# Two-layer decoder trunk on one core: the last expert's last weights in another order, and the last embedding gate by halves of its inner dimension

**Trace summary.** One profiled execution on the slowest core, in us unless ns is written; L12 is line 12 of the kernel. 1 busy time (PEld: TensorE's weight loads), 2 busy tenths in 40 slices (PEclk: granted clock), 3 DMA queues, 4 the chain that ended last, 5 costly groups with the idle time before them and its releaser, 6 DMA issues.

```text
span 1857.0 us, 27271 instructions
## 1 busy us (share of the span) xinstructions
PE 1825.9 (98%) x8934; PEld 1525.7 (82%) x8934; DVE 1472.1 (79%) x1689; ACT 1246.2 (67%) x1565; POOL 129.9 (7%) x200
## 2 busy tenths in 40 slices
PE   8999999999999999999999999999999999999996
PEld 7888888888888888887888888888888888888875
DVE  5555776665676556777999999999999999999996
ACT  5555655444456555656778787787888878878874
POOL 1300000000002100001200101001010010010000
PEclk9999999999999999999999999999999999999998
DMA  8543245555546543247999999999999999999981
GB/s 331 209 168 129 92 142 193 184 192 190 184 174 231 204 157 109 99 151 279 382 373 376 390 365 388 380 370 391 368 384 383 368 392 365 388 384 352 419 351 57
DMA packets 74033, 512.57 MB, mean 276 GB/s; under 512 B 8256, under 2 KB 8256, under 8 KB 14064
## 3 DMA queue, kind: packets, MB, share of 16 engines
q1 hardware_dynamic: 69232, 494.76, 69.3%
q0 software_dynamic: 4736, 16.95, 3.2%
HBM read 502.76 MB, written 8.91 MB: 276 GB/s over the span
## 4 chain that ended last, share of the span: by engine, by line
PE 94%; DVE 2%; issue 2%; ACT 1%; POOL 1%; DMA 0%; POOLq 0%; ACTq 0%; DVEq 0%; SPq 0%
PE ps L1694 28%; PE ps L1695 28%; PE ps L1701 28%; PE ps L1870 2%; PE ps L2117 1%; PE ps L1852 1%; PE ps L1827 1%; PE ps L1803 1%; PE ps L1813 1%; PE ps L1712 1%; PE ps L1737 1%; DVE lo L1100 0%; PE ps L1714 0%; PE ps L1718 0%; PE ps L1863 0%
## 5 line engine op out<-in xcount | busy, mean ns | idle before, releaser
L1100 DVE TENSOR_TENSOR lo<-raw,hi 128x1024 fp32r<-128x1024 f32 (+1 forms) x940 | 1100.3, 1211 | 191.7 <-ACT hi L667 189.5
L667 ACT ACTIVATE hi<-raw 128x1024 fp32r<-128x1024 f32 (+1 forms) x940 | 968.8, 1050 | 325.9 <-PE ps L1701 309.2
L1694 PE MATMUL ps<-hi,hs_hi 128*128 128x512 f32 x896 | 356.2, 398 | 0.0
L1695 PE MATMUL ps<-hi,hs_lo 128*128 128x512 f32 x896 | 349.8, 390 | 0.0
L1694 PE MATMUL ps<-hi,hT_hi 128*128 128x512 f32 x768 | 307.2, 400 | 2.5 <-DVE hT_lo L1152 1.1
L1695 PE MATMUL ps<-hi,hT_lo 128*128 128x512 f32 x768 | 300.6, 391 | 0.0
L1701 PE MATMUL ps<-lo,hs_hi 128*128 128x512 f32 x896 | 277.0, 390 | 1.1 <-DVE lo L1100 1.1
L1701 PE MATMUL ps<-lo,hT_hi 128*128 128x512 f32 x768 | 205.8, 390 | 0.0
L1701 PEld LDWEIGHTS ps<-lo,hs_hi 128*128 128x128 f32 x896 | 168.4, 188 | 37.7 <-DVE lo L1100 1.5
L1694 PEld LDWEIGHTS ps<-hi,hs_hi 128*128 128x128 f32 x896 | 168.8, 188 | 33.4
L1695 PEld LDWEIGHTS ps<-hi,hs_lo 128*128 128x128 f32 x896 | 168.9, 189 | 33.2
(11 more groups left out here) (312 smaller groups left out, 1712.4 us busy)
## 6 DMA issues: line engine op xcount, KB each, us to landing
raw<-in_stream SPq DMA_DIRECT2D x468, 1024.0 KB, 5.2
ybuf<-xs POOLq DMA_DIRECT2D x2, 1024.0 KB, 5.5
xs<-in_x SPq DMA_DIRECT2D x2, 512.0 KB, 5.9
gain<-in_ffn_norm POOLq DMA_DIRECT2D x2, 512.0 KB, 7.5
gain<-in_ple_norm POOLq DMA_DIRECT2D x2, 512.0 KB, 6.8
hbuf<-hnf POOLq DMA_DIRECT2D x1, 1024.0 KB, 5.1
xs<-ybuf POOLq DMA_DIRECT2D x1, 1024.0 KB, 12.2
out_x<-hnat SPq DMA_DIRECT2D x4, 256.0 KB, 2.3
```

The lines of the kernel that those rows point to most:

```text
L667: a.activation(dst, src, ACT.Copy).then_inc(hi_done, 1)
L1100: v.tensor_tensor(dst, src, h, ALU.subtract).then_inc(lo_done, 1)
L1694: pe.matmul(o, ah, wh[:, kk, :], start=(first and kk == 0), stop=False)
L1695: pe.matmul(o, al, wh[:, kk, :], start=False, stop=False)
```

**Starting point.**

| | before |
|---|---|
| median of 3 runs | 1858.26 us (1857.97 to 1860.01) |
| the profiled execution, its own time | 1858.86 us |
| its span in the trace | 1857.0 us |
| TensorE busy share of the span | 98% |
| VectorE, ScalarE busy share | 79%, 67% |
| VectorE `lo` of one unit, mean | 1211 ns |
| ScalarE `hi` of one unit, mean | 1050 ns |
| granted TensorE clock, mean | 0.994 |

**Task.**

```python
for i in range(2):                    # x is 256 x 1024, float32
    ...                               # attention branches; layer 0 has a dense SwiGLU
    h = rms_norm(x, ffn_norm[i])
    out = zeros_like(h)               # layer 1: 8 experts, each 1024 -> 3584 -> 1024, top 2 of 8
    for e in range(8):
        out += gates[..., e:e+1] * ((silu(h @ w_gate[e]) * (h @ w_up[e])) @ w_down[e])
    x = x + out
    h = rms_norm(x, ple_norm[i])
    x = x + sigmoid(h @ ple_w_gate[i]) * (p[i] @ ple_w_proj[i])
return rms_norm(x, final_norm)
```

**Modification.** Ahead of it, the last step of the last expert is gate (4 units), up (4), then down columns 0 to 511 of steps 6 and 7 (4 units) and down columns 512 to 1023 of both (4 units). The activations of the last step get tiles of their own (`eaT2_hi`, `eaT2_lo`). The add-back of columns 0 to 511 comes between the last two pairs of down units, and the turns of the first half of `x` come before the add-back of the second half. The embedding gate first takes inner rows 0 to 511 for all output columns (columns 0 to 511 in two units, then 512 to 767 and 768 to 1023 in one unit each, with matmuls 256 columns wide), then inner rows 512 to 1023 in the same order. Sigmoid, multiplication, addition and mean square follow in three parts (512, 256 and 256 columns). ScalarE splits units further ahead of the turned activations. The building of the selection matrix of a possible further pass moves to an earlier step. The last scale of columns 512 to 1023 takes its gain in the same instruction, from `x`. The stream in HBM is laid out in the new order.

```diff
+        LAST_TURN = (0, 1, 4, 5)
+        GATE_PARTS = ((0, CH, (0, 1)), (CH, 256, (2, 6)), (CH + 256, 256, (3, 7)))
+        def last_groups(dst):
+            return ([dst[:, 4 * h:4 * h + 4, P * t:P * t + P] for h, t in groups],
+                    [ps[:, j, :].rearrange("p (k q) -> p k q", q=P) for j in LAST_TURN])
...
+            def last_round(h, base):
+                his, banks = last_groups(hT_hi)
+                for t in range(T):
+                    a.wait_ge(x_turned, base + (t + 1))
+                    a.activation(his[2 * h + t], banks[2 * h + t], ACT.Copy).then_inc(x_hi, 1)
+            def ple_part(j, u, dyn):
+                y, (c0, w, banks) = layers[1], GATE_PARTS[j]
+                done(u, dyn)
+                scale_ready(y.n3)
+                for t in range(T):
+                    a.activation(psg[:, t, c0:c0 + w], ps[:, banks[t], 0:w], ACT.Sigmoid, scale=col(y.n3, t)).then_inc(y.pev_act, 1)
+            def square_part(j):
+                c0, w, _ = GATE_PARTS[j]
+                for t in range(T):
+                    a.wait_ge(layers[1].padd, 2 * j + t + 1)
+                    a.activation(junk[:, 2 * (j % 2) + t, 0:w], xs[:, t, c0:c0 + w], ACT.Square,
+                                 accum_out=ss[:, 2 * j + t:2 * j + t + 1]).then_inc(nfin.sq, 1)
...
-                for f in range(2, NF):
+                for f in range(2, NF - 1):
                     step(bl + 20 + 12 * (f - 2), dq, rq, q * (NF * NE) + (el * NF + f), sel_t=(f == 2))
-                cur[0] = bl + 80
-                split_to(bl + 81, dq, rq)
-                a.wait_ge(e_tr, q * (NF * NE) + NE * NF)
+                ub, chl = bl + 68, q * (NF * NE) + (NE * NF - 1)
+                cur[0] = ub
+                split_to(ub + 5, dq, rq)
+                a.wait_ge(e_tr, chl)
                 a.activation(eaT_hi[:], ps[:, 6, :].rearrange("p (k s) -> p k s", s=P), ACT.Copy).then_inc(e_hi, 1)
-                split_to(bl + 84, dq, rq)
-                y_round(0, bl + 81, dq)
-                y_round(1, bl + 83, dq)
+                split_to(ub + 7, dq, rq)
+                a.wait_ge(e_actd, chl + 1)
+                done(ub + 3, dq)
+                a.activation(e_sig[:], ps[:, 0, :], ACT.Sigmoid).then_inc(e_sigd, 1)
+                split_to(ub + 12, dq, rq)
+                a.wait_ge(e_tr, chl + 1)
+                a.activation(eaT2_hi[:], ps[:, 6, :].rearrange("p (k s) -> p k s", s=P), ACT.Copy).then_inc(e_hi, 1)
+                split_to(ub + 15, dq, rq)
+                y_round(0, ub + 11, dq)
+                split_to(ub + 16, dq, rq)
+                y_round(1, ub + 15, dq)
+                last_round(0, q * T)
             dyn, de = (npv - 1) * (UPE * NE), (npv - 1) * (16 * 7 * NE)
             n3, g0 = layers[1].n3, PLG0[1]
             kw = dict(dyn=dyn, de=de)
             cur[0] = g0
-            split_to(g0 + 3, **kw)
-            hT_round(n3, 0)
+            split_to(g0 + 4, **kw)
             square(n3, 0)
-            hT_round(n3, 1)
+            last_round(1, npv * T)
+            split_to(g0 + 7, **kw)
             square(n3, 1)
-            split_to(g0 + 7, **kw)
-            ple_gate(1, 0, dyn)
             split_to(g0 + 8, **kw)
-            square(nfin, 0, layers[1].padd)
-            ple_gate(1, 1, dyn)
-            square(nfin, 1, layers[1].padd)
+            ple_part(0, g0 + 5, dyn)
+            square_part(0)
+            ple_part(1, g0 + 6, dyn)
+            square_part(1)
+            ple_part(2, g0 + 7, dyn)
+            square_part(2)
             scale_ready(nfin)
+            a.wait_ge(x_gained, T)
...
-                for f in range(2, NF):
+                for f in range(2, NF - 1):
                     step(bl + 20 + 12 * (f - 2), dq, q * (NF * NE) + (el * NF + f))
-                cur[0] = bl + 80
-                split_to(bl + 81, dq)
-                v.wait_ge(e_hi, q * (NF * NE) + NE * NF)
+                    if f == 3:
+                        v.wait_ge(e_st, q + 1)
+                        v.tensor_scalar(slot[:], slot[:], -float(P), None, ALU.add).then_inc(r_msk, 1)
+                        v.wait_ge(r_msk, q + 2)
+                        build(0)
+                ub, chl = bl + 68, q * (NF * NE) + (NE * NF - 1)
+                cur[0] = ub
+                split_to(ub + 5, dq)
+                v.wait_ge(e_hi, chl)
                 v.tensor_tensor(eaT_lo[:], ps[:, 6, :].rearrange("p (k s) -> p k s", s=P), eaT_hi[:],
                                 ALU.subtract).then_inc(e_lo, 1)
-                split_to(bl + 83, dq)
-                v.wait_ge(e_st, q + 1)
-                v.tensor_scalar(slot[:], slot[:], -float(P), None, ALU.add).then_inc(r_msk, 1)
-                v.wait_ge(r_msk, q + 2)
-                build(0)
-                split_to(bl + 84, dq)
+                split_to(ub + 8, dq)
+                gate_up(chl)
+                split_to(ub + 10, dq)
+                up(chl, ub + 7, dq)
+                split_to(ub + 11, dq)
+                v.wait_ge(e_hi, chl + 1)
+                v.tensor_tensor(eaT2_lo[:], ps[:, 6, :].rearrange("p (k s) -> p k s", s=P), eaT2_hi[:],
+                                ALU.subtract).then_inc(e_lo, 1)
+                split_to(ub + 14, dq)
                 y_rest(0)
-                y_rest(1)
+                split_to(ub + 16, dq)
                 v.wait_ge(x_back, q * 16 + 16)
-                for c in range(2):
+                def last_rest(h, base):
+                    his, (los, banks) = last_groups(hT_hi)[0], last_groups(hT_lo)
+                    for t in range(T):
+                        v.wait_ge(x_hi, base + (t + 1))
+                        v.tensor_tensor(los[2 * h + t], banks[2 * h + t], his[2 * h + t], ALU.subtract).then_inc(x_lo, 1)
+                def add_rows(c):
                     v.wait_ge(e_scat, q * 2 + (c + 1))
                     for t in range(T):
                         m = xs[:, t, CH * c:CH * c + CH]
                         ins = v.tensor_tensor(m, m, ps[:, 2 + 4 * t + c, :], ALU.add)
                     ins.then_inc(e_xadd, 1)
-                    if c == 0:
-                        v.wait_ge(e_xadd, q * 2 + 3)
-                        gain_ready(layers[1].n3)
-                        for t in range(T):
-                            v.tensor_tensor(hnat[:, t, 0:CH], xs[:, t, 0:CH], gain[:, 0:CH], ALU.mult).then_inc(e_hn, 1)
+                add_rows(0)
+                v.wait_ge(e_xadd, q * 2 + 3)
+                gain_ready(layers[1].n3)
+                for t in range(T):
+                    v.tensor_tensor(hnat[:, t, 0:CH], xs[:, t, 0:CH], gain[:, 0:CH], ALU.mult).then_inc(e_hn, 1)
+                y_rest(1)
+                last_rest(0, q * T)
+                add_rows(1)
             dyn = (npv - 1) * (UPE * NE)
             n3, g0 = layers[1].n3, PLG0[1]
             cur[0] = g0
             v.sem_inc(n3.hn, 2)
             v.wait_ge(e_xadd, npv * 2 + 2)
+            split_to(g0 + 1, dyn)
             for j in range(2, 4):
                 x_gain(n3, j)
-            split_to(g0 + 1, dyn)
-            hT_rest(n3, 0)
-            split_to(g0 + 3, dyn)
-            hT_rest(n3, 1)
+            split_to(g0 + 4, dyn)
+            last_rest(1, npv * T)
+            split_to(g0 + 7, dyn)
             mean_square(n3)
-            split_to(g0 + 7, dyn)
+            split_to(g0 + 8, dyn)
             v.wait_ge(x_kept, npv * 16)
-            ple_gate(1, 0, nfin)
-            split_to(g0 + 8, dyn)
-            ple_gate(1, 1, nfin)
-            mean_square(nfin)
+            gain_ready(nfin)
+            def ple_part(j):
+                y, (c0, w, _) = layers[1], GATE_PARTS[j]
+                c = min(j, 1)
+                v.wait_ge(y.pout, 2 * c + 2)
+                for t in range(T):
+                    m, xm = psg[:, t, c0:c0 + w], xs[:, t, c0:c0 + w]
+                    v.wait_ge(y.pev_act, 2 * j + t + 1)
+                    v.tensor_tensor(m, m, pp[c][:, t, c0 - CH * c:c0 - CH * c + w], ALU.mult).then_inc(y.pev_vec, 1)
+                for t in range(T):
+                    m, xm = psg[:, t, c0:c0 + w], xs[:, t, c0:c0 + w]
+                    v.wait_ge(y.pev_vec, 2 * j + t + 1)
+                    v.tensor_tensor(xm, xm, m, ALU.add).then_inc(y.padd, 1)
+            def last_gain(t):
+                v.tensor_tensor(hnat[:, t, 0:CH], xs[:, t, 0:CH], gain[:, 0:CH], ALU.mult).then_inc(x_gained, 1)
+            ple_part(0)
+            ple_part(1)
+            v.wait_ge(layers[1].padd, 2)
+            last_gain(0)
+            v.wait_ge(nfin.sq, nfin.g + 2)
+            link(v.tensor_scalar(part[:], ss[:, 0:2], 1.0 / D, EPS, ALU.mult, ALU.add))
+            v.wait_ge(nfin.sq, nfin.g + 4)
+            link(v.scalar_tensor_tensor(out=part[:], in0=ss[:, 2:4], scalar=1.0 / D, in1=part[:], op0=ALU.mult, op1=ALU.add))
+            ple_part(2)
+            last_gain(1)
+            v.wait_ge(nfin.sq, nfin.g + 6)
+            v.scalar_tensor_tensor(out=ms[:, 0:2], in0=ss[:, 4:6], scalar=1.0 / D, in1=part[:],
```

(90 more changed lines are left out.)

**After the run.** Change in run time: -0.42%.

| | before | after |
|---|---|---|
| median of 6 runs each | 1858.60 us (1857.97 to 1860.18) | 1851.13 us (1850.06 to 1851.78) |
| ratio after / before, 95% interval | | 0.9958 (0.9949 to 0.9968) |
| profiled execution, its own time / span | 1858.86 / 1857.0 us | 1851.78 / 1850.0 us |
| TensorE busy share | 98% | 99% |
| granted TensorE clock, mean | 0.994 | 0.995 |

The change made the kernel 7.5 us faster. Both kernels turn the activations of the last step but one behind the second gate unit of the last step, with the same work ahead of it and the same work behind it, so this turn is a common mark.

A forecast was written before the change was run, and what follows sets the result against it. The prediction took a chain of dependences, not TensorE's throughput, to bound the kernel where the change acts. Waits gave 6.3 us and the end 0.9 us, 7.2 us together: 1858.3 - 7.2 = 1851.1 us, range 1848.9 to 1854.4 us.

The forecast's parts named there:

- The waits before the gate and the slow first unit give back 6.3 us: Last activations to first gate unit: 8.1 us lost, 1.8 us of waits left, so 6.3 us given back.
- the loss in the old kernel: Up to the first gate unit's end: 12.6 us of work in 19.3 us, plus a 1.41 us wait; 8.1 us lost.
- three waits to remain: Around the gate's start: about 0.5 us, 0.7 us and 0.5 us still waited, 1.8 us together.
- The middle one: Behind the second y_lo: a wait of 0.7 us for the split of the first half of x.
- The work stays the same, if 256-column matmuls take half of 0.229 us: Embedding gate: narrow matmuls add no time, provided each takes half of a 0.229 us matmul.
- The end gets 0.9 us shorter, because the three parts queue up: Last matmul to last scale, 6.12 us: about 0.9 us less; ScalarE's part-one squares stand before part two's sigmoids.
- The slow clock goes with the waits: First gate unit, behind the waits: granted clock 0.54, 1821.91 to 1826.45; its loss counted within the 6.3 us given back.
- The feared way: Whole gate: new waits keep the clock low, eight units at 4.54 us, 14.3 us more, 1865.4 us; slower 0.02.

**Why the prediction was right, and where its terms were off.**

The prediction, 1851.1 us with a range of 1848.9 to 1854.4 us, met the measured 1851.13 us (1858.60 us before). That it lay within 0.03 us of the median is luck. It added up 6.3 us in front of the end and 0.9 us at the end, 7.2 us in all; the traces show 6.6 us from waits and clock, 0.6 us lost to narrow matmuls and 1.75 us at the end, 7.7 us in all, and the medians 7.5 us, from a median before that lay 0.3 us above the one it started from.

**The main cause.** In the last 65 us the old kernel had TensorE stop for single chains of turn, split and add, with nothing else to do. The new order puts down units or gate units beside each chain, and this is the main cause: 4.9 us of 7.7 us are waits that independent work now covers. By the traces, from the turn of activations inside the last expert step to the last matmul's end TensorE needs 48.63 us instead of 54.60 us, and the end behind it 4.41 us instead of 6.16 us, 7.72 us in all. That divides as follows:

| part | us | how it is known |
|---|---|---|
| waits and spread-out turns covered | 4.9 saved | the rest: 5.97 - 1.68 + 0.61 |
| clock that no longer falls | 1.7 saved | old kernel with its waits filled by unused matmuls: first gate unit 2.84 us instead of 4.54 us, same start |
| 256-column matmuls | 0.6 lost | gate with 512-column matmuls only: 48.02 us instead of 48.63 us |
| end behind the last matmul | 1.75 saved | 6.16 us before, 4.41 us after |

The first row is a remainder and was not measured by itself, but the records fit it: 1.41 + 0.66 + 0.72 + 1.27 + 1.07 = 5.13 us of idle before and 0.69 + 0.56 = 1.25 us after, and sixteen turns that take 2.07 us instead of 3.23 us, 5.0 us in all. Of the 3.23 us, 0.7 us came from the low clock; with the waits filled by unused matmuls those turns ran at the full clock, and the gate started no earlier.

**"The waits before the gate and the slow first unit give back 6.3 us": nearly right, in part because two errors cancelled.** Waits and clock gave back 6.6 us; with the narrow matmuls, which the prediction priced at nothing, it was 5.97 us. The prediction took the loss in the old kernel as 8.1 us, with 0.16 us for each turn, from eight turns of 1.26 us that pause in the middle for the second token. In the changed kernel the next matmul starts 0.79 us behind the start of eight turns whose input is ready. At 0.10 us a turn and 0.227 us a matmul (2.72 us for the twelve of an undisturbed gate unit) the loss was about 9 us, and about 2.5 us of it stayed instead of 1.8 us. The prediction expected three waits to remain, of 0.5, 0.7 (for the split of the first half of `x`) and 0.5 us; there were two in the records, 0.69 us for the second `y_lo` and 0.56 us for the low part of the first gate unit. The middle one hardly showed: the first gate matmul starts 0.49 us behind the start of the last add-back matmul, where 0.23 us is the steady step. The remainder of the 2.5 us is short gaps around the pauses. Both new orders are needed. With only the expert's new order the kernel took 1854.5 us, and TensorE again waited 2.10 us for the second half of x; with only the gate's new order it took 1854.4 us, and the waits of 1.41, 0.66 and 0.72 us ahead of the turns of `x` stayed.

**"The work stays the same, if 256-column matmuls take half of 0.229 us": the condition did not hold.** They start 0.120 us apart (24 of them in 2.87 us), not 0.115 us, and four units of 24 of them cost 0.6 us over four units of 512-column matmuls. The Trainium skill, "TensorE: Matmul & The Clock Gate", section "Back-to-back issue gap", gives N / 2.4 + 2.5 ns for isolated matmuls, an estimate of 109 ns for 256 columns; the trace measures 120 ns for this float32r stream with a weight load ahead of each matmul, and the measurement decides.

**"The end gets 0.9 us shorter, because the three parts queue up": the queue was there, but the larger part of the saving was missed.** Measured: 1.75 us. The queue is there: the last sigmoids start at 1841.18 us, 0.78 us behind the last matmul, when ScalarE is done with the squares of part two. What the prediction missed was VectorE's order. Before, each token's chain was multiplication, addition and gain, one after the other at 0.69 us each, so that the first token's gain stood ahead of the second token's addition. Now the two multiplications and the two additions run in pairs; the gain of these last columns is part of the last scale, and the gain of the other columns comes behind both additions. With this order and one 512-column last part the end took 5.12 us, so 1.04 us come from the order (pairs and moved gain together; no run separates them) and 0.71 us from the narrow parts. As the narrow matmuls cost 0.61 us, that variant took 1851.1 us, the same as the changed kernel: the division into 256 columns was worth nothing in sum.

**"The slow clock goes with the waits": shown.** In the old kernel TensorE had stood idle 0.66, 0.72 and 1.27 us, and in the short gaps around them, when the clock fell to 0.50 at about 1818.8 us; it came back to 1.00 at about 1825.5 us, while the first gate unit ran. Filling the waits with 18 unused matmuls kept it at 1.00 in the profiled run without moving the start of any step behind a wait, and the kernel took 1857.65 us against 1859.09 us. The Trainium skill, "TensorE: Matmul & The Clock Gate", says in "Part 1: The HAM clock gate" that half rate is the default and that activity releases it; the trace agrees, with 0.50 (1.2 GHz) behind the idle stretch and 1.00 (2.4 GHz) after matmuls had run back to back.

**The feared way, a clock that stays low through the whole gate, did not come.** In the profiled run, the slowest of the six (1850.06 to 1851.78 us), the clock stayed at 1.00 through the whole gate. The other five have only a mean clock over the whole execution, 0.996 to 0.997.

**The splits further ahead** are a condition of the new order and no gain of their own: with one unit less split ahead TensorE waited 1.68 us in the middle of the gate, and the kernel took 1852.9 us.

**What to carry to other kernels.**

When TensorE is busy 98% of the span, the rest can still be worth work: read the waits of the last stage one by one and ask for each which independent unit of the stream could stand beside it. A split of a gate's sum by its inner dimension lets it start with half of its input, at the price of more accumulating banks. Before making the last part narrow, look at what stands between two tokens' additions on the vector engine: here the order was worth more than the width, and it cost nothing.

**What the runs showed of the hardware that was not expected.**

Eighteen matmuls whose results nobody reads made the old kernel 1.4 us faster (ratio 0.9991, interval 0.9982 to 1.0000), because the clock stayed at 1.00 over the first gate unit of the profiled run. Over the whole execution the mean granted clock was 0.995 to 0.997 in its eleven runs, and 0.993 to 0.995 in the fifteen of the old kernel beside them.

What a fallen clock costs depends on what stands in the low stretch. It cost 1.7 us in the old kernel, where 3.1 of the 6.7 us of low clock lay ahead of the gate, in waits and in turns that delayed nothing. With only the gate's order changed, the first gate unit started earlier and ran wholly at the low clock, 5.29 us; the runs of that kernel fall into two groups 3 us apart, six with a mean granted clock of 0.996 and four with 0.994 to 0.995.

With one unit less split ahead in the changed kernel, a single wait of 1.68 us between stretches of steady matmuls left the clock at 1.00, while the old kernel's waits of 0.66, 0.72 and 1.27 us, one close behind the other, were followed by its fall.
